# The first pass over U of a PEER layer: low parts on GpSimd, shorter chunks of choosing, gate groups spread wider

### What does this kernel compute?

```python
def peer_ffn(h, lp):                      # h: tokens x 1024
    q = (hb @ lp['peer_wq']).reshape(PEER_BLOCK, PEER_HEADS, 2, PEER_DK // 2)
    s = jnp.einsum('thcd,hcnd->thcn', q, lp['peer_keys']).astype(jnp.float32)
    sv, si = lax.top_k(s, PEER_TOPK)      # 8 heads, 2 halves, 16 of 128 keys
    cand = (sv[:, :, 0, :, None] + sv[:, :, 1, None, :]).reshape(PEER_BLOCK, PEER_HEADS, PEER_TOPK * PEER_TOPK)
    cv, ci = lax.top_k(cand, PEER_TOPK)
    i1 = jnp.take_along_axis(si[:, :, 0], ci // PEER_TOPK, -1)
    i2 = jnp.take_along_axis(si[:, :, 1], ci % PEER_TOPK, -1)
    e = i1 * N_KEYS + i2                  # one of 16384 experts
    gate = jax.nn.softmax(cv, -1)
    act = jax.nn.gelu(jnp.einsum('td,thkd->thk', hb, lp['peer_u'][e]).astype(jnp.float32))
    return jnp.einsum('thk,thkd->td', (gate * act).astype(hb.dtype), lp['peer_v'][e])
```

### Which lines change?

GpSimd makes the low part of every third tile (j % 3 == 2) under a semaphore of its own; whoever waited for a low part waits for the maker of that tile. A chunk of choosing takes 16 tiles in place of 20, and `spend` puts a step in at each 2700 ns of choosing in place of 2150. The gate groups are on steps 83 to 124 (three on four steps) in place of 103 to 126 (four on three steps). GpSimd's product of a selection with the key numbers is cut in four operations of two heads, taken at most two at a time after a low part; what is left is done ahead of the first gate group.

```diff
-    SPAN = 20
+    SPAN = 16
+    PAUSE = 2700
+    HOT_PARTS = 4
-    turn_at = {SPAN * (n + 1) + 13 if n < 4 else 5 * SPAN + 4: n for n in range(5)}
+    turn_at = {SPAN * (n + 1) + 11 if n < 4 else 5 * SPAN + 4: n for n in range(5)}
-        gates_at.setdefault(5 * SPAN + 3 + 3 * g // 4, []).append(g)
-    last_step = max(gates_at) + 2
+        gates_at.setdefault(5 * SPAN + 3 + 4 * g // 3, []).append(g)
+    last_step = max(max(gates_at) + 2, NT - 1)
+        def on_pool(j):
+            return j % 3 == 2
+        def wait_parted(eng, j):
+            if on_pool(j):
+                eng.wait_ge(parted_pool, j // 3 + 1)
+            else:
+                eng.wait_ge(parted, j + 1 - (j + 1) // 3)
     # sync and tensor
-                    sp.wait_ge(parted, j + 1)
+                    wait_parted(sp, j)
-                pe.wait_ge(parted, j + 1)
+                wait_parted(pe, j)
     # vector
             def part_u(j):
+                if on_pool(j):
+                    return
                 dve.wait_ge(rounded, j + 1)
-                if at_step[1] >= 2150:
-                    at_step[1] -= 2150
+                if at_step[1] >= PAUSE:
+                    at_step[1] -= PAUSE
                     step()
-                    dve.wait_ge(numbered, 2 * n + c + 1)
+                    dve.wait_ge(numbered, HOT_PARTS * (2 * n + c + 1))
                     nc.vector.tensor_tensor(hot[r, c], value, slot, ALU.is_equal).then_inc(placed, 1)
+                    placed_at.append((at_step[0], n, c))
     # gpsimd, written anew behind vector
+            def part_u(j):
+                pool.wait_ge(rounded, j + 1)
+                nc.gpsimd.tensor_tensor(u_lo[:, j % RH], u_raw[:, j % RU], u_hi[:, j % RH].bitcast(F32),
+                                        ALU.subtract).then_inc(parted_pool, 1)
+            def number_hot(n, c, part):
+                rows = tiles[n][1]
+                r = slice(0, rows)
+                heads = HEADS // HOT_PARTS
+                which = sif[r, c * HEADS + part * heads:c * HEADS + (part + 1) * heads, :] \
+                    .rearrange("p h (o j) -> p h o j", o=1).broadcast_to([rows, heads, TOPK, TOPK])
+                hot4 = hot[r, c].rearrange("p (h a) j -> p h a j", h=HEADS)[:, part * heads:(part + 1) * heads]
+                if part == 0:
+                    pool.wait_ge(placed, 2 * n + c + 1)
+                nc.gpsimd.tensor_tensor(hot4, hot4, which, ALU.mult).then_inc(numbered, 1)
+            # make_b(g): the four rows of a group as before, its waits for chosen and laid at g == 0
+            pool.wait_ge(loaded, 48)
+            todo = [(at, n, c, part) for at, n, c in placed_at for part in range(HOT_PARTS)]
+            for j in range(last_step + 3):
+                if j < NT and on_pool(j):
+                    part_u(j)
+                    for _ in range(2):
+                        if todo and todo[0][0] + 2 < j:
+                            number_hot(*todo.pop(0)[1:])
+                for g in gates_at.get(j - 2, ()):
+                    while todo:
+                        number_hot(*todo.pop(0)[1:])
+                    make_b(g)
```

More of the change, by code:

```diff
@@ L2191, in search_stage @@
         g_stored = k.sems(ctx, "g_stored0", "g_stored1")
-        (rounded, parted, up, dots_laid, loaded, scored, copied, lowered, exped, placed, numbered, chosen, turned, laid, chain,
+        (rounded, parted, parted_pool, up, dots_laid, loaded, scored, copied, lowered, exped, placed, numbered, chosen, turned, laid, chain,
          both_made, a_made, b_made, weighted, spread, taken) = k.sems(
-            ctx, "rounded", "parted", "up", "dots_laid", "loaded", "scored", "copied", "lowered", "exped", "placed", "numbered",
+            ctx, "rounded", "parted", "parted_pool", "up", "dots_laid", "loaded", "scored", "copied", "lowered", "exped", "placed", "numbered",
             "chosen", "turned", "laid", "chain", "both_made", "a_made", "b_made", "weighted", "spread", "taken")
         block = ctx.enter_context(nc.Block())
+        placed_at = []
+        def on_pool(j):
[5 more added lines that the diff above has]
+                eng.wait_ge(parted, j + 1 - (j + 1) // 3)
         @block.sync
@@ L2357, in _ @@
                     take_gates(g)
[L2359 to L2381, removed]
         @block.vector
@@ L2527, in _, with make_b @@
             ch.link(nc.vector.tensor_copy(f.place[:], place[:]))
+        @block.gpsimd
+        def _(pool):
+            def part_u(j):
[12 more added lines that the diff above has]
+                nc.gpsimd.tensor_tensor(hot4, hot4, which, ALU.mult).then_inc(numbered, 1)
+            def make_b(g):
+                if g == 0:
+                    pool.wait_ge(chosen, 5)
+                    pool.wait_ge(laid, 2)
+                if g >= per_chunk:
+                    pool.wait_ge(spread, g - per_chunk + 1)
+                for t in range(GRAN // 2):
+                    r = g * GRAN % TB + t
+                    last = nc.gpsimd.tensor_scalar(wide[:, 1, r, :], slots[:], picked[:, 1, g * GRAN + t:g * GRAN + t + 1], None,
+                                                   ALU.is_equal)
+                last.then_inc(b_made, 1)
+            pool.wait_ge(loaded, 48)
[10 more added lines that the diff above has]
+                    make_b(g)
 def experts_stage(k, h, f, us, ys, ys_in):
```

### What did one profiled run look like?

The page is one execution under the profiler, slowest core; times in us unless marked ns, Lnnn a source line. Parts: engine busy times, 40 slices in busy tenths (PEclk is TensorE's granted clock), DMA queues, the critical chain, the costliest instruction groups (busy, mean ns, idle before and its releaser), DMA issues. The chain is left out here.

```text
span 2849.0 us, 51519 instructions
## 1 busy us (share of the span) xinstructions
PE 2557.2 (90%) x20574; PEld 2158.9 (76%) x20574; DVE 1438.1 (50%) x3163; ACT 1047.8 (37%) x1851; POOL 890.6 (31%) x782
## 2 busy tenths in 40 slices
PE   7986887997857998799999888799999999999999
PEld 6985874885536978799999877676777777777768
DVE  3356444315744223479999855344444444444444
ACT  2123111124622120234444466544444444445442
POOL 0000000000000000001111455477777777777740
PEclk9988997996877999999999999899999999999999
DMA  3210002422111121155656544799999999999961
GB/s 120 82 35 22 4 5 89 126 73 89 47 50 67 53 89 30 60 179 184 185 183 184 154 163 173 278 342 338 341 350 344 363 337 364 341 339 344 367 234 48
DMA packets 208071, 511.23 MB, mean 179 GB/s; under 512 B 31970, under 2 KB 100322, under 8 KB 206370
## 3 DMA queue, kind: packets, MB, share of 16 engines
q1 hardware_dynamic: 151522, 340.04, 35.6%
q0 software_dynamic: 56320, 167.98, 16.1%
HBM read 463.49 MB, written 48.56 MB: 180 GB/s over the span
## 5 line engine op out<-in xcount | busy, mean ns | idle before, releaser
L2368 POOL TENSOR_TENSOR wide<-wide,sif 128x2048 f32<-128x2048 f32 (+1 forms) x10 | 52.7, 5266 | 1557.4 <-DVE wide L2484 1557.4
L2627 POOL DMA_INDIRECT dots<-dots,place x320 | 368.7, 1152 | 125.7 <-issue 97.2
L2631 POOL DMA_INDIRECT v_row<-in_peer_v,expert x320 | 364.2, 1138 | 97.5 <-issue 97.5
L2765 DVE TENSOR_TENSOR v_lo<-v_raw,v_hi 128x1024 fp32r<-128x1024 f32 x128 | 157.2, 1228 | 370.7 <-ACT v_hi L2711 370.7
L2233 PE MATMUL ps<-h_hi,u_hi 128*128 128x320 f32 x1024 | 321.3, 314 | 12.1 <-DVE u_lo L2390 12.1
L2233 PE MATMUL ps<-h_lo,u_hi 128*128 128x320 f32 x1024 | 317.3, 310 | 0.0
L2233 PE MATMUL ps<-h_hi,u_lo 128*128 128x320 f32 x1024 | 317.1, 310 | 0.0
L2653 PE MATMUL ps<-h_hi,u_hi 128*128 128x256 f32 x1024 | 299.4, 292 | 11.4 <-DVE u_lo L2760 11.4
L2653 PE MATMUL ps<-h_lo,u_hi 128*128 128x256 f32 x1024 | 291.1, 284 | 0.0
L2653 PE MATMUL ps<-h_hi,u_lo 128*128 128x256 f32 x1024 | 290.8, 284 | 0.0
L2653 PEld LDWEIGHTS ps<-h_hi,u_hi 128*128 128x128 f32 x1024 | 196.7, 192 | 86.7 <-issue 70.0
(11 more groups left out here) (497 smaller groups left out, 5302.1 us busy)
## 6 DMA issues: line engine op xcount, KB each, us to landing
u_raw<-in_peer_u SPq DMA_DIRECT2D x256, 512.0 KB
v_raw<-in_peer_v SPq DMA_DIRECT2D x128, 512.0 KB, 6.1
dots<-dots SPq DMA_DIRECT2D x128, 160.0 KB, 1.8
g<-gate_matrix SPq DMA_DIRECT2D x32, 512.0 KB, 9.9
wt<-in_w_in SPq DMA_DIRECT2D x24, 512.0 KB, 3.6
pages<-in_cmp_pages SPq DMA_DIRECT2D x64, 128.0 KB, 2.0
kv_pages<-in_sel_pages SPq DMA_DIRECT2D x64, 128.0 KB, 2.0
wt<-in_w_zg SPq DMA_DIRECT2D x16, 512.0 KB, 3.6
```

Of the source, the lines that this page charges most:

```text
L2368: nc.gpsimd.tensor_tensor(hot4, hot4, which, ALU.mult).then_inc(numbered, 1)
L2627: nc.gpsimd.indirect_dma_start(dots[:, s:s + 1], None, dots_flat, bass.IndirectOffsetOnAxis(f.place[:, s:s + 1], 0)).then_inc(d_got[s % SL ...
L2631: nc.gpsimd.indirect_dma_start(v_row(s), None, v_rows, bass.IndirectOffsetOnAxis(f.expert[:, s:s + 1], 0)).then_inc(v_got[s % SLOTS], 16)
L2765: nc.vector.tensor_tensor(v_lo[:, j % 2], v_raw[:, j % RV], v_hi[:, j % 2].bitcast(F32), ALU.subtract).then_inc(v_parted, 1)
```

### What were the times without the change?

| what | value |
|---|---|
| time, median of 3 | 2856.55 us |
| the profiled execution's own time, and its span | 2850.82 us, 2849.0 us |
| busy: PE, DVE, ACT, POOL | 90%, 50%, 37%, 31% |
| low parts L2390, first and last start | 1223.1 us, 1792.6 us |
| L2390: 128 operations, idle before them | 180.4 us busy, 128.8 us idle, 128.2 of it until ACT u_hi |
| last tile and group of the stage, start of PEld L2271 | 1803.58 us |
| first SyncE loads of the next stage | 1814.65 us |
| matmuls L2233, 3 x 1024 | 321.3 + 317.3 + 317.1 us busy, overlapping |

### Faster or slower?

Change in run time: +0.79%.

The kernel became slower: 2872.2 us, median of 8 runs (2861.34 to 2884.29), against 2856.08 us before (8 runs, 2844.2 to 2862.13). The ratio is 1.0079, with a 95% interval of 1.0056 to 1.0102.

A forecast was written before the change was run, and what follows sets the result against it. Choosing was taken as balanced between TensorE and VectorE (312 us), the gate phase as TensorE-bound plus gaps (243): 555 us against 580, 25 less. With 6 more after the last tile, gain 31: 2826 us, range 2806 to 2850.

The forecast's parts named there:

- Low parts on GpSimd are covered by two tiles of lead: While choosing: a low part on GpSimd takes 2.8 us and comes later than VectorE's, but 7 us of lead cover it.
- the way to the other side that the forecast named: GpSimd's queued low parts lock VectorE out, 43 tiles each 1.5 us late: 65 us against 31, 2891 us; chance slower 0.08.
- 62.5 us for a chunk of 16 tiles: Choosing: VectorE and TensorE balanced at 59 us per chunk, estimated at 62.5, so 312 us for 80 tiles.
- the allowance: Choosing: the estimate of 62.5 us per chunk set above the balanced 59 us of VectorE and TensorE.
- Three groups on four tiles relieve ScalarE, 13 us of gaps are left: Gate phase: 230 us of TensorE work, ScalarE no limit, 13 us of gaps allowed, 243 us in all.
- The window of 197 us: Gate phase before the change: last 28 tiles take 197 us, 159 of it TensorE work, some 38 us gaps.
- the 6 us at the end: After the last tile: 11 us pass before the next stage; the last group comes earlier, which gives 6 us more.

### Why was the prediction wrong?

The forecast was a gain of 31 us, to 2826; the kernel lost 16 by the medians (2872.2 us) and 22.6 by the ratio of 1.0079. Read from the stores of the tiles' products, the first 80 tiles took 318.2 us against 312 forecast, the rest 281.9 against 243, and the stretch after the last tile 7.9 against 5.

**The main cause of the loss is a queue that no term of the sum held.** In the changed kernel GpSimd may take two quarter products of a selection after each third tile's low part. The eight quarters of a chunk so need four low parts, twelve tiles, and in between GpSimd is idle with quarters left to do (4.01 us in the one looked at). VectorE needs them some nine tiles into the next chunk. It stood still for up to 11.03 us, with the low part of TensorE's next tile queued behind that wait; two tiles took 12.65 and 16.12 us in place of 3.52. The forecast read GpSimd's products only as something that locks VectorE out for their duration, and did not place them in time against the addition on VectorE that uses them. With up to four quarters taken at a time and nothing else changed, the kernel took 2857.2 us (ratio 1.0010), and the stage was 21.7 us shorter, against 23.8 us that the change had added.

**Its side cost was the clock.** After TensorE had stood idle for 10.39 us in the longer of these stops, the next tile ran at a granted clock of 0.62 and took 5.7 us for 3.5.

**"Low parts on GpSimd are covered by two tiles of lead": right.** They took 2.56 us each, and TensorE waited for them 1.2 us in all while choosing. So the way to the other side that the forecast named, each of these tiles 1.5 us late, is not what happened. The end it named came, by another road. What the low parts on GpSimd are worth shows only with four quarters at a time: 12.7 us over the first 82 tiles (307.38 against 320.06 with all of them on VectorE); the kernel's ratio was 1.0010 against 1.0046. With two at a time, taking them back to VectorE changed nothing (ratio 1.0076 against 1.0079).

**"62.5 us for a chunk of 16 tiles": near by luck.** The 80 tiles took 318.2 us against 312 forecast, but not by the forecast's mechanism. With four quarters at a time they took 299.7, 60 for a chunk: the allowance was 12 us too large and hid most of the 18.5 us that the queue cost there.

**"Three groups on four tiles relieve ScalarE, 13 us of gaps are left": the term that missed by most.** From the store of tile 80 to that of tile 127, 47 of the 48 tiles, it took 281.9 us against 243 forecast. The forecast had no term for the loads of U. SyncE waits at each of the eight 2 MB stores of the gate matrix for the last group's copy, 5.0 us at the first and 1.6 to 2.9 at the others, so the next load goes out late, and then beside the 2 MB. ScalarE waited 29.0 us for loads in this phase, where before the change it waited 5.6. With that store issued one step later, the tiles from 82 on took 21.7 us less; in four pieces of 512 KB on four steps, 33.2 us less (241.70 against 274.87), with TensorE busy 212 of 223 us. Those 11 us of idle time are near the 13 allowed: with the loads in time, ScalarE was no limit, as forecast. The Trainium skill, "Trainium Kernel Development and Optimization", Key Constraints, says that DMAs issued from the different queues run on the same 16 DMA engines and interleave; by that another queue for the store would mend the order but not the 2 MB beside the loads. No run here shows it, as all these stores and loads go out from SyncE.

**The gaps of before were of another kind, and larger than read.** The window of 197 us held the low parts of 26 tiles and not of 28; by the stores the last 28 tiles took 206.6 us, 47 above TensorE's work of 159. Loads account for little of them, with 5.6 us of waits; in the trace TensorE waits 26 us for the groups' weighing and copies on ScalarE. No run changed the kernel before, so how these gaps divide stays open.

**A stop behind the last chunk was in no term either.** The eight quarters of the last chunk are made in a row, in 9.94 us, when VectorE already waits for them. TensorE stood idle for 8.3 us, and tile 84 took 13.31 us. No run removed it.

**Spreading the groups was itself a loss, and the 6 us at the end did not come.** With the groups as dense as before the change, and four quarters at a time, the kernel took 2839.2 us (ratio 0.9964), the stage 16.3 us less than with them spread: 10.3 in the tiles after 82 and 5.7 in the tail, the stretch after the last tile, which fell to 2.23 us. In the gate phase TensorE was busy 215 us at a granted clock of 0.99, against 223 at 0.94 with the groups spread. Spread to step 124, the last chunk's store is issued 1.6 us before the last tile's (1819.81 and 1821.39 us) and the stage ends only when it has landed: in the changed kernel the tail was 7.87 us against 10.26 before, 2.4 less and not 6.

Together, in one order of undoing: stage after 608.0 us, less 21.7 for the quota, less 16.3 for the spreading, leaves 570.0, which is 14.2 below the 584.2 of before. The parts of the change that are left there, low parts on GpSimd and chunks of 16 tiles with the groups starting earlier, gain, but less than half of the 31 us forecast: 8.0 us in the tail and 7.8 after tile 82, while the first 82 tiles took 1.7 us more than before. The store in pieces and four quarters at a time were not run together.

### What carries over to other kernels?

When work is cut into quarters that a helper engine takes at fixed slots, count the slots up to the point at which the consumer needs the last one; the helper's share of busy time says nothing about it. A rule such as "two per slot" holds a queue back even while the engine is idle. When work is spread out to relieve one engine, look at what becomes the next limit. Here ScalarE's waits for loads in the gate phase were 5.6 us before and 29.0 once the groups were spread. Look at what the queue that issues the loads holds: in this kernel a store that waits for its data holds back every load behind it.

### What did the runs show of the hardware that was not expected?

- VectorE and GpSimd block each other only in some operations. Beside GpSimd's products VectorE's two-input operation of 2.28 us took 6.70 before the change, while the sum over a selection (TENSOR_REDUCE, one input) took 2.273 to 2.286 us in all ten cases with four quarters at a time, four of which ran beside work of GpSimd (one from 1436.66 us, beside a low part from 1437.09). The Trainium skill, "SBUF — State Buffer", section "Who interferes with whom", says that a VectorE instruction with two SBUF inputs contends with a GpSimd instruction that reads SBUF, and that `tensor_reduce` never does on trn2; both agree with these numbers.
- A load of U that shares the DMA engines with a 2 MB store lands late: ScalarE waited 5.62 us for one issued 1.8 us behind the store or sooner, and 1.5 us in all, from 1578 to 1801 us, when the store went in pieces of 512 KB.
- A stop of 10 us cost more than 10: with the granted clock of 0.62 after it the next tile took 2.2 us more.
